# First attention's outputs with tokens in partitions, and six shift products taken in a norm's pause

## The edit

The value products swap their operands, so that an output stands with 128 tokens in partitions and the head's channels along the free axis. ScalarE then sums the squares of each row (16 small instructions), VectorE takes the roots and scales the rows in place, and TensorE transposes the scaled outputs into four banks; ScalarE and VectorE split them into high and low parts with the gain as the scale. The sums over partitions, the diagonals and the spread are gone. The six pairs of segment 3 leave the latent projections: each is loaded as one tile of 1 MB during the output projection, and multiplied in the pause of the norm `ffn` in place of six of the seven idle products; their result is copied by ScalarE, transposed by TensorE and added to segment 3 by VectorE before the norm's rows are split.

```diff
-        pair_after = {(24 + 21 * p // 15 if p < KT else 47 + 15 * (p - KT) // (KT - MOVED - 1)): p for p in range(2 * KT - MOVED)}
+        pair_after = {24 + 21 * p // 15: p for p in range(KT)}
+        LATE = KT - MOVED
+        late_tiles = [proj[:, a:a + 8, :].rearrange("p t n -> p (t n)") for a in (0, 32, 40, 24, 16, 8)]
+        late_issued = {4: (0,), 18: (1,), 20: (2,), 22: (3,), 31: (4, 5)}
...
 # SyncE
+            def late_pair(p):
+                if p == 0:
+                    sp.wait_ge(dn_spread, 2)
+                elif p < 3:
+                    sp.wait_ge(scored, 12)
+                elif p == 3:
+                    sp.wait_ge(pv_done, 6)
+                else:
+                    sp.wait_ge(ada_used, ADA * 5 * KT)
+                k = MOVED + p
+                sp.dma_start(late_tiles[p], w_ada[0][k * P:(k + 1) * P, 3 * D:4 * D]).then_inc(late_pair_landed[p], 16)
...
 # GpSimd
-                    for a in range(3):
+                    for a in (0, 2, 1):
+                        if a == 1:
+                            pool.wait_ge(late_turned, 1)
                         nc.gpsimd.memset(ada_acc(a), 0.0).then_inc(acc_cleared, 1)
...
 # ScalarE
+            def head_squares(i):
+                act.wait_ge(o_stored, i + 1)
+                for c in range(4 * i, 4 * i + 2 * QT):
+                    if c:
+                        act.wait_ge(dn_sq, c)
+                    nc.scalar.activation(o_square[:, :], o_tok(i)[:, c % 4, :], ACT.Square, accum_out=head_sum[:, c:c + 1]).then_inc(dn_sq, 1)
...
-                for h in range(2):
-                    nc.scalar.activation(work[:, h, :], proj[:, DQ + 4 * h:DQ + 4 * h + 4, :], ACT.Square).then_inc(dn_sq, 1)
...
+            def head_hi(h):
+                act.wait_ge(dn_spread, h + 1)
+                nc.scalar.activation(acts[:, 4 * h:4 * h + 4, 0:S], head_rows(h), ACT.Copy, scale=gain[:, 0:1]).then_inc(dn_hi, 1)
...
             root(tok(0), tok(1))
+            act.wait_ge(late_used, LATE)
+            nc.scalar.activation(mod_rows, ps[:, LATE_BANK, :], ACT.Copy).then_inc(late_copied, 1)
             act.wait_ge(mod_ready, 3)
+            act.wait_ge(late_ready, 1)
             norm_split("ffn", shift=3)
...
 # VectorE
             def head_scales():
                 finish_row(3)
-                dve.wait_ge(dn_sum, 1)
-                inverse_root(ps[:, 4, 0:HEADS * QT], 1.0 / P, head_root, head_mean, head_tmp)
+                dve.wait_ge(dn_sq, HEADS * QT)
+                inverse_root(head_sum[:, :], 1.0 / P, head_root, head_mean, head_tmp)
                 for h in range(2):
-                    n = HEADS * QT // 2
-                    V.tensor_tensor(work[:, 2 + h, :].rearrange("p (c n) -> p c n", n=P), ident.unsqueeze(1).to_broadcast([P, n, P]),
-                                    head_root[:, h * n:(h + 1) * n].unsqueeze(2).to_broadcast([P, n, P]), ALU.mult).then_inc(dn_diagonal, 1)
...
+                    for i in (2 * h, 2 * h + 1):
+                        last = V.tensor_tensor(o_tok(i), o_tok(i), head_root[:, 4 * i:4 * i + 4].unsqueeze(2).to_broadcast([P, 4, P]), ALU.mult)
+                    last.then_inc(dn_normed, 1)
+
+            def head_low(h):
+                dve.wait_ge(dn_hi, h + 1)
+                V.scalar_tensor_tensor(acts[:, 4 * h:4 * h + 4, S:2 * S], head_rows(h), gain[:, 0:1],
+                                       acts[:, 4 * h:4 * h + 4, 0:S].bitcast(F32), ALU.mult, ALU.subtract).then_inc((dn_low, o_split)[h], 1)
...
             spread_root(tok(0))
             dve.wait_ge(mod_ready, 3)
+            dve.wait_ge(late_turned, 1)
+            shifts_3 = mods[:, 3 * KT:4 * KT].rearrange("p (j c) -> p j c", c=4)
+            V.tensor_tensor(shifts_3, shifts_3, ps[:, LATE_BANK + 1, :].rearrange("p (c j n) -> p n j c", c=4, j=4)[:, 0], ALU.add).then_inc(late_ready, 1)
+            dve.wait_ge(late_ready, 1)
             dve.wait_ge(rs_spread, 1)
...
 # TensorE
-                for j in range(2):
-                    for kt in range(QT):
-                        last = M(ps[:, 7, j * S:(j + 1) * S], vtok(DV)[:, kt, (2 * i + j) * P:(2 * i + j + 1) * P], diff_pT[:, kt, j, :],
-                                 start=kt == 0, stop=kt == QT - 1)
+                for t in range(QT):
+                    for j in range(2):
+                        for kt in range(QT):
+                            last = M(ps[:, 7, (2 * t + j) * P:(2 * t + j + 1) * P], diff_pT[:, kt, j, t * P:(t + 1) * P],
+                                     vtok(DV)[:, kt, (2 * i + j) * P:(2 * i + j + 1) * P], start=kt == 0, stop=kt == QT - 1)
...
-            hooks = {0: lambda: diff_values(3), 1: key_sum, 2: key_turn, 3: head_sums, 4: rows_3}
+            def head_turn(h):
...
+                pe.wait_ge(dn_normed, h + 1)
+                for i in (2 * h, 2 * h + 1):
+                    for t in range(QT):
+                        for j in range(2):
+                            last = nc.tensor.transpose(head_rows(h)[:, 2 * (i % 2) + j, t * P:(t + 1) * P], o_tok(i)[:, 2 * t + j, :], ident)
+                last.then_inc(dn_spread, 1)
+
+            hooks = {0: lambda: diff_values(3), 1: key_sum, 2: key_turn, 4: rows_3, 6: lambda: head_turn(0), 7: lambda: head_turn(1)}
...
-            idle_products(2)
+            late_pair(0)
+            late_pair(1)
             line_pad(80)
             piece_stats("ffn", 3)
+            late_pair(2)
             gather_stats("ffn")
-            idle_products(2)
+            for p in range(3, LATE):
+                late_pair(p)
             line_pad(32)
             spread_root(ps[:, 5, 0:S])
-            idle_products(3)
+            pe.wait_ge(late_copied, 1)
+            for c in range(4):
+                last = nc.tensor.transpose(ps[:, LATE_BANK + 1, c * P:(c + 1) * P], mod_rows[:, c * P:(c + 1) * P], ident)
+            last.then_inc(late_turned, 1)
+            idle_products(1, LATE_BANK)
```

More of the change, by code:

```diff
@@ L51 @@
 RING = 4
-SUM_AT = 57
 N_MOD = 6
@@ L165, in build @@
         gain = sb("gain", [P, 1])
+        o_square = sb("o_square", [P, P])
+        head_sum = sb("head_sum", [P, HEADS * QT])
         tables = sb("tables", [P, 4, S])
@@ L203, in build @@
         stat_rows = work[:, 6, S:2 * S]
+        o_tok = lambda i: proj[:, DQ + 2 * i:DQ + 2 * i + 2, :].rearrange("p a n -> p (a n)").rearrange("p (c n) -> p c n", n=P)
+        head_rows = lambda h: ps[:, 4 + 2 * h:6 + 2 * h, :].rearrange("p b (j n) -> p (b j) n", n=S)
         head_root, head_mean, head_tmp = (work[:, 6, k * HEADS * QT:(k + 1) * HEADS * QT] for k in range(3))
@@ L258, in build @@
         TURN_BANK = {4: 5, 5: 7, 6: 4, 7: 5, 8: 7, 9: 4, 10: 7, 11: 7}
-        SUM_ROWS = {4: proj[:, 8:10, :], 8: proj[:, 48:50, :], 9: work[:, 0, 0:NC], 10: work[:, 0, 0:NC], 11: work[:, 0, 0:NC]}
+        SUM_ROWS = {4: work[:, 3, 0:2 * S].rearrange("p (a n) -> p a n", a=2), 8: proj[:, 48:50, :], 9: work[:, 0, 0:NC], 10: work[:, 0, 0:NC], 11: work[:, 0, 0:NC]}
         SUM_ROWS.update({5 + k: proj[:, 48 + 2 * k:50 + 2 * k, :] for k in range(3)})
@@ L287, in build @@
         p_turned, pT_ready, pv_done, o_stored = (sem(n) for n in ("p_turned", "pT_ready", "pv_done", "o_stored"))
-        dn_sq, dn_sum, dn_diagonal, dn_spread, dn_normed, dn_hi = (
-            sem(n) for n in ("dn_sq", "dn_sum", "dn_diagonal", "dn_spread", "dn_normed", "dn_hi"))
+        dn_sq, dn_normed, dn_spread, dn_hi, dn_low = (
+            sem(n) for n in ("dn_sq", "dn_normed", "dn_spread", "dn_hi", "dn_low"))
         o_hi, o_split = sem("o_hi"), sem("o_split")
@@ L315, in build @@
             tiles_issued[n] = tiles_issued.get(n, ()) + (u,)
-        pair_after = {(24 + 21 * p // 15 if p < KT else 47 + 15 * (p - KT) // (KT - MOVED - 1)): p for p in range(2 * KT - MOVED)}
-        PAIRS_AHEAD = sum(n < SUM_AT for n in pair_after)
+        pair_after = {24 + 21 * p // 15: p for p in range(KT)}
+        LATE = KT - MOVED
+        late_tiles = [proj[:, a:a + 8, :].rearrange("p t n -> p (t n)") for a in (0, 32, 40, 24, 16, 8)]
+        late_issued = {4: (0,), 18: (1,), 20: (2,), 22: (3,), 31: (4, 5)}
+        late_pair_landed = [sem(f"late_pair_landed{i}") for i in range(LATE)]
+        late_used, late_copied, late_turned, late_ready = (sem(n) for n in ("late_used", "late_copied", "late_turned", "late_ready"))
         halves_after = {37: (0,), 38: (1,), 39: (2,), 41: (3, 4), 45: (5, 6), 46: (7, 8), 47: (9, 10), 49: (11, 12), 51: (13,),
@@ L390, in build @@
         out1_done = [max(p for p, (h, r, c) in enumerate(OUT1) if r == q) for q in range(4)]
+        LATE_BANK = 2 * ((first["out1"][1] + OUT1[-1][0] + 1) % 2)
         X2_BANKS = ((0, 1), (2, 3), (0, 1), (6, 7))
@@ L480, in ada_pair @@
                     last = p - PAIRS + 1
-                    sp.wait_ge(ada_used, ADA * (2 * KT + last) + (HALVES if last > PAIRS_AHEAD else 0))
-                seg, k, half = 2 + p // KT, p if p < KT else p - KT + MOVED, D // ADA
+                    sp.wait_ge(ada_used, ADA * (2 * KT + last))
```

(80 more changed lines are left out.)

## What the kernel has to compute

```python
silu_c = jax.nn.silu(c)
mod = silu_c @ w_ada[l] + b_ada[l]
shift_m, scale_m, gate_m, shift_f, scale_f, gate_f = jnp.split(mod, N_MOD, axis=-1)
h = modulate(rmsnorm(x, g_norm_mix[l]), shift_m, scale_m)
proj = h @ w_in[l]
...
o_diff = diff_attention(dq, dk, dv, lam)                      # (1, 256, 8, 128)
o_diff = rmsnorm(o_diff, g_diff_sub[l]) * (1.0 - lambda_init) # over the 128 of each head
o_diff = o_diff.reshape(b, s, DIFF_WIDTH)
...
mix = jnp.concatenate([o_diff, o_mla], axis=-1) @ w_out[l]
x = x + gate_m[:, None, :] * mix
h = modulate(rmsnorm(x, g_norm_ffn[l]), shift_f, scale_f)
f = jnp.square(jax.nn.relu(h @ w_ff1[l])) @ w_ff2[l]
```

## The kernel as it stood

| | |
|---|---|
| median of 3 runs | 2586.71 us (2582.69 to 2593.8) |
| profiled execution, its own time | 2587.24 us |
| its span, granted clock | 2585.6 us, 0.994 |
| TensorE matmul busy | 2512.2 us (97%) |
| VectorE busy | 1957.8 us (76%) |
| ScalarE busy | 1141.6 us (44%) |
| HBM read | 654.62 MB, 254 GB/s over the span |
| chain that ended last | PE 79%, DVE 9%, DMA 6%, ACT 3%, issue 2% |

### One profiled run, no edit

The page is one execution under the profiler, slowest core; times in us unless marked ns, Lnnn a source line. Parts: engine busy times, 40 slices in busy tenths (PEclk is TensorE's granted clock), DMA queues, the critical chain, the costliest instruction groups (busy, mean ns, idle before and its releaser), DMA issues.

```text
span 2585.6 us, 45165 instructions
## 1 busy us (share of the span) xinstructions
PE 2512.2 (97%) x17142; PEld 2266.0 (88%) x17142; DVE 1957.8 (76%) x2056; ACT 1141.6 (44%) x1335; POOL 182.5 (7%) x288
## 2 busy tenths in 40 slices
PE   6999999999999999999999999999989999999997
PEld 4777889789989988998999999999969898898986
DVE  4567799788887887889868979888777566575665
ACT  3334544444444444444434444544454444444443
POOL 5200000200100010100000000001010000000000
PEclk8999999999999999999999999999999999999999
DMA  9999868689889887885867765578847676676764
GB/s 369 386 321 347 298 227 270 211 284 313 300 301 302 292 304 238 294 305 189 262 210 237 237 213 170 172 257 286 273 154 244 205 240 226 211 243 217 225 216 139
DMA packets 312769, 658.64 MB, mean 255 GB/s; under 512 B 31367, under 2 KB 37790, under 8 KB 312382
## 3 DMA queue, kind: packets, MB, share of 16 engines
q1 hardware_dynamic: 279712, 539.04, 61.7%
q0 software_dynamic: 32480, 117.56, 13.8%
q10 hardware_dynamic: 446, 0.21, 0.0%
HBM read 654.62 MB, written 2.10 MB: 254 GB/s over the span
## 4 chain that ended last, share of the span: by engine, by line
PE 79%; DVE 9%; DMA 6%; ACT 3%; issue 2%; SPq 1%; DVEq 0%; ACTq 0%
PE ps L2145 18%; PE ps L2116 9%; PE ps L2117 9%; PE ps L2146 9%; PE ps L2118 9%; PE ps L2193 6%; PE ps L2195 6%; PE ps L2194 6%; DMA raw<-in_w_ff 3%; DVE lo L1178 3%; DMA raw<-in_w_in 2%; DVE work L1203 1%; ACT hi L724 1%; PE ps L2360 1%; DVE proj L1394 1%
## 5 line engine op out<-in xcount | busy, mean ns | idle before, releaser
L1178 DVE TENSOR_TENSOR lo<-raw,hi 128x1024 fp32r<-128x1024 f32 (+2 forms) x868 | 1038.8, 1212 | 512.4 <-ACT hi L724 509.6
L724 ACT ACTIVATE hi<-raw 128x1024 fp32r<-128x1024 f32 (+2 forms) x868 | 901.6, 1049 | 1156.0 <-PE ps L2118 401.8
L2145 PE MATMUL ps<-acts,hi 128*128 128x512 f32 x2048 | 673.4, 383 | 7.9 <-DVE lo L1178 5.5
L2116 PE MATMUL ps<-acts,hi 128*128 128x256 f32 x2384 | 669.5, 281 | 10.7 <-DVE acts L1513 4.7
L2117 PE MATMUL ps<-acts,hi 128*128 128x256 f32 x2384 | 658.0, 276 | 0.0
L2118 PE MATMUL ps<-acts,lo 128*128 128x256 f32 x2384 | 657.7, 276 | 0.0
L2146 PE MATMUL ps<-acts,lo 128*128 128x256 f32 x2048 | 558.2, 273 | 0.0
L2116 PEld LDWEIGHTS ps<-acts,hi 128*128 128x128 f32 x2384 | 458.1, 192 | 43.1 <-issue 35.0
L2117 PEld LDWEIGHTS ps<-acts,hi 128*128 128x128 f32 x2384 | 458.3, 192 | 1.5 <-issue 1.0
L2118 PEld LDWEIGHTS ps<-acts,lo 128*128 128x128 f32 x2384 | 458.5, 192 | 0.2
L2145 PEld LDWEIGHTS ps<-acts,hi 128*128 128x128 f32 x2048 | 387.0, 189 | 65.6 <-DVE lo L1178 7.5
(11 more groups left out here) (311 smaller groups left out, 2445.6 us busy)
## 6 DMA issues: line engine op xcount, KB each, us to landing
raw<-in_w_ff SPq DMA_DIRECT2D x512, 512.0 KB, 4.7
raw<-in_w_in SPq DMA_DIRECT2D x232, 512.0 KB, 4.7
ada_ring<-in_w_ada POOLq DMA_DIRECT2D x150, 512.0 KB, 5.5
proj<-in_w_ada SPq DMA_DIRECT2D x98, 512.0 KB, 8.9
proj<-in_w_ada POOLq DMA_DIRECT2D x64, 512.0 KB, 5.4
ada_ring<-in_w_ada SPq DMA_DIRECT2D x38, 512.0 KB, 6.5
raw<-in_w_out SPq DMA_DIRECT2D x32, 512.0 KB, 5.8
raw<-in_w_o SPq DMA_DIRECT2D x32, 512.0 KB, 5.6
```

Source lines behind the costliest of these rows:

```text
L724: nc.scalar.activation(hi[n % SPLIT][:, 0:k], raw[n % RAW][:, 0:k], ACT.Copy).then_inc(hi_ready, 1)
L1178: V.tensor_tensor(lo[n % SPLIT][:, 0:k], raw[n % RAW][:, 0:k], hi[n % SPLIT][:, 0:k].bitcast(F32), ALU.subtract)\
L2116: M(out, h, right_hi, start=start, stop=False)
L2145: M(out[:, j, :], h[:, t, js], both, start=k == 0, stop=False)
```

## Measured

Change in run time: +0.45%.

The changed kernel took 2598.08 us (median of 14 runs, 2593.51 to 2602.16) against 2585.52 us for the kernel before (14 runs). The ratio is 1.0045, with a 95% interval of 1.0036 to 1.0054, which is 11.6 us (the two medians alone differ by 12.6 us). The forecast was 2583 us, between 2575 and 2591 us; the change went the other way, and out of the range.

What follows compares the result with a forecast made beforehand. The prediction took TensorE to bound the kernel where the pairs stood, with DMA full as well. It summed -7 - 2.5 + 5 + 1 = -3.5 us to 2583 us, with 8 in 10 for 2575 to 2591 us.

Steps and rivals of the forecast that it cites:

- The pairs in the latent projections: Taking six pairs out of the value and latent projections frees 8.4 us of TensorE, of which 7 us are counted.
- the price of a pair: In the value and latent projections, one pair was taken to cost 1.4 us of TensorE, six 8.4 us.
- the step from TensorE's busy time to time gained: Of 8.4 us freed, 7 counted, since TensorE already waits 1.8 us on VectorE in the last attention step.
- The head norm: Sums (3.6 us) and spread (3.7) go, transposes (2.8) and value products (1) come: 3.5 us of TensorE, 2.5 counted as gain.
- The loads: Six tiles, 6 MB, move to the output projection; most hides behind the chunks split ahead, 1 us allowed.
- The strongest way to the other side: Late tiles crowd out the weights' chunks and TensorE starves for 3 MB, some 8 us, ending at 2591 us.
- The pause: Before the feed-forward, late pairs and the work after them make it start about 5 us later.
- Three pairs in place of two idle products: In the pause before the feed-forward, three late pairs take 4.2 us where two idle products took 1.8 us.
- The third pair ahead of the gather: In the pause before the feed-forward, it delays the gather by about 1 us.
- the copy, transposes and addition: After the last pair, ahead of the norm's rows in the pause, they take some 1.5 us more.

## Looking back

### Why the prediction was wrong

**The main cause.** The six products of segment 3 were moved from a place where they cost 3.1 us to one where they cost about 10.9 us. With the products left out of the kernel before, it took 2582.23 us (ratio 0.9988). With the changed kernel's products and loads left out it took 2589.18 us (1.0003); with the loads alone put back 2591.58 us (1.0021); with the products in the pause as well, which is the changed kernel, 2598.08 us (1.0045). By the ratios that is 4.7 us for the loads and 6.2 us for the pause. The new head norm, that is, the normalisation of the attention's outputs with tokens in partitions, added 4.9 us when it was put in alone (2592.46 us, 1.0019). So -3.1, +4.9, +4.7 and +6.2 us make about +12.7, and 11.6 were measured. Each of these terms, and the 10.9 us too, is known to within 3 or 4 us.

**The pairs in the latent projections: right in direction, about double in size.** The forecast took 7 us off, from six pairs at 1.4 us of TensorE each, because TensorE showed no gap there. The price was misread: the 1.4 us belonged to the one pair that ran while the clock fell to half. The other five took 1.06 or 1.07 us, and all six 6.75 us, not 8.4. Leaving the pairs out was worth 3.1 us, or 4.5 us where the second attention's values begin in the trace. Most of what is missing between 6.75 and 4.5 us went into waits in that trace, the longest a new one of 1.4 us for VectorE's part of the query latent. So two steps failed: the price of a pair, and the step from TensorE's busy time to time gained.

**The head norm: wrong in sign, the worst step.** The forecast counted 2.5 us off, from 7.3 us of sums and spread against 2.8 us of transposes and 1 us for the value products. Alone, the head norm took 4.9 us more, so this term was off by 7.4 us, the most of all. The work it removed was not on the path: in the kernel before, the sums of squares (3.6 us) filled the time in which VectorE emptied a bank, and TensorE came to it without a wait; without the sums TensorE waits 5.3 us there. The work it added is on the path: the first eight transposes were put between the last two chunks of the query projection, and TensorE stood 2.9 us before them until VectorE had scaled the rows. With the transposes put behind the last chunk, and nothing else changed, the head norm alone took 2588.49 us (1.0002). So their order is a part of the cost, 4.4 us by the ratios, give or take 4, and 1 to 1.7 us by the trace. That the lost sums cost the rest is read from the waits and wasn't tried by itself. The Trainium skill's page "TensorE: Matmul & The Clock Gate", section "Step-by-step: what each phase is for", says that matmuls stay in program order and that only weight loads are pulled ahead; the trace agrees, for the last chunk's products did not pass the waiting transposes in those 2.9 us.

**TensorE's clock was not in the forecast.** In the changed kernel the granted clock of 320 to 340 us is 0.66 on average, that is, most of it ran at 1.2 instead of 2.4 GHz; TensorE had stood idle for 4.0 us, until 321.84 us, and the kernel before has 1.00 there. In the pause it is 0.74 between 470 and 480 us, after 2.5 us idle. The last three pairs took 5.28 us there; at the 1.06 us of a pair at full clock they would have taken 3.2, so by this estimate the clock cost about 2 us in the pause. An attempt to measure the clock alone by idle products in the waits of the head norm failed, since the products were twice as long as reckoned, and the kernel took 2594.52 us.

**The loads: 1 us forecast, 4.7 measured.** The forecast saw 344 GB/s between 420 and 440 us and took it that the chunks split ahead would hide 6 MB more. They did not: the same row had the DMA engines' share at 0.96, which left little room. With the tiles the stretch ran at 400 GB/s and a share of 1.03, and one 512 KB chunk took 12.12 us to land. In the kernel with the loads alone ScalarE waited 11.5 us for chunks between 415 and 445 us, and for none in the one without them. The size is uncertain: 4.7 us by the ratios, 2.4 by the medians, 4.3 in the traces up to the end of this stretch. The strongest way to the other side that the forecast named, late tiles that crowd out the weights' chunks, is what happened; it was given 8 us and cost 4.7, but it was left out of the sum. The Trainium skill's page "DMA: Bandwidth & Descriptors", section "Issuing engines are not separate DMA queues", says that transfers run on the same 16 DMA engines and interleave, whoever issues them; the trace agrees as far as it goes, for SyncE issued both kinds here: with three 1 MB tiles among them the chunks took a median of 8.7 us to land between 400 and 450 us, and 5.9 us without.

**The pause: 5 us forecast, 6.2 measured, near in part by luck.** The traces add up to 6.9 us from the third statistics (the third of the norm's four partial sums of squares) to the first row of the norm. Three pairs in place of two idle products were counted at 2.4 us and took 3.8, since the pairs ran at half clock. The third pair ahead of the gather was counted at 1 us and took 0.4; the copy, transposes and addition were counted at 1.5 us and took 0.9. Another 1.8 us were not foreseen: TensorE begins the fourth statistics 2.0 us after ScalarE's last square, with nothing in the trace that it waited for. Between the two pairs and the statistics stand 80 instructions of padding (waits on a semaphore that was met long before), whose time may show now that short products stand ahead of them; that wasn't tried.

**The sum.** Of -7, -2.5, +5 and +1 us, the runs gave -3.1, +4.9, +6.2 and +4.7. The pause, argued from a chain of waits, came near; the terms argued from busy time or from slack that no row showed (the pairs, the head norm, the loads) did not.

### What to carry to other kernels

Work that fills a wait costs nothing, so taking it away gains nothing, and work moved into a pause is on the path if the pause's end needs its result; before moving either, read which wait ends last at both places. Take the price of an instruction from many of its kind and look at the clock they ran at: here one pair at 1.4 us stood for five at 1.06. Where an engine runs its queue in order, put an instruction that waits behind everything that is ready, even at the price of starting it later. And before a load is moved into a stretch, read the DMA engines' share there and not only the rate: here it was 0.96 already, and with the tiles the chunks landed later.

### What the hardware showed that was not expected

TensorE's clock fell to half after idle times that the kernel before mostly avoids: the half clock between 300 and 500 us covers 3.4 us of the kernel before and about 24 us of the changed one, by the records of the granted clock. The length of one idle time doesn't settle it: the same wait of 1.83 us in the last attention step, near 300 us, was followed by half clock in the kernel before (302.8 to 306.2 us) and not with the new head norm alone, where the clock stayed at 1.00 until 325 us.

Late by 12.1 us at the end of the pause, the profiled execution ended only 6.9 us later. Followed by VectorE's work on the same chunk of weights, it was 10.7 us late at 526 us, 6.8 us at 1039 us and 4.9 us at 1104 us, all in the first block's feed-forward; after that the lag grew to 6.9 us again. Why it shrank and grew wasn't pursued.
